# Part of five output-projection halves computed during group C's attention pairs

## The edit

For the halves 2 to 6 the five products of groups A and B are issued inside C's loop, two in one step and three in the next, into bank 0, which is otherwise used for C's mean squares. VectorE then multiplies the sum by the gate into a scratch tile and adds it to x5, one step of the loop later. After the loop these five halves start with the products of group C. The other halves, and all counts of products, stay as they were. The counts in waits on `wo_full`, `part_ready` and `wo_added` are raised by five.

```diff
+FIRST_OUT = (2, 3, 4, 5, 6)
+FIRST_PRODUCTS = {1: [(2, 0, 2)], 2: [(2, 2, 5)], 3: [(3, 0, 2)], 4: [(3, 2, 5)], 5: [(4, 0, 2)], 6: [(4, 2, 5)],
+                  9: [(5, 0, 2)], 10: [(5, 2, 5)], 11: [(6, 0, 2)], 12: [(6, 2, 5)]}
+N_FIRST_OUT = len(FIRST_OUT)
...
             if 1 <= i <= n:
                 s.append(("norm",) + pairs[i - 1])
+            s.extend(("first_out", j) for j in summed)
+            s.extend(("first",) + p for p in products.get(i, ()))
+            summed = [p[0] for p in products.get(i, ()) if p[2] == MIX["c"]]
...
-    softmax_pairs([("c", hp, t) for hp in range(H_C // 2) for t in range(5)])
+    softmax_pairs([("c", hp, t) for hp in range(H_C // 2) for t in range(5)], products=FIRST_PRODUCTS)
...
+            def out_first(step):
+
+                i, k0, k1 = step[1:]
+                t, c = divmod(i, 2)
+                c0, n = tokens(t)
+                before = SCHEDULE[:SCHEDULE.index(step)]
+                if step == first_steps[0]:
+                    pe.wait_ge(wout_in, 16)
+                    pe.wait_ge(o_free, o_uses["pv", "c", 0, 0])
+                if k0 == 0:
+                    if FIRST_OUT.index(i):
+                        pe.wait_ge(part_ready, FIRST_OUT.index(i))
+                    if ("means", 0) in before:
+                        pe.wait_ge(log_ready, 3)
+                for k in range(k0, k1):
+                    ins = mm(bank[0][0:n, :], o_t[:, k, c0:c0 + n], w_out_sb[:, k, 512 * c:512 * c + 512],
+                             start=(k == 0), stop=(k == MIX["c"] - 1), skip_group_check=True)
+                if k1 == MIX["c"]:
+                    ins.then_inc(wo_full, 1)
...
                 elif kind == "means":
                     pe.wait_ge(c_squared, key[0] + 1)
+                    pe.wait_ge(part_ready, len([st for st in SCHEDULE[:SCHEDULE.index(step)] if st[0] == "first_out"]))
...
-                        pe.wait_ge(part_ready, i - 3)
-                    for k in range(max([st[3] for st in SCHEDULE if st[0:2] == ("out", i)], default=0), KD):
+                        pe.wait_ge(part_ready, N_FIRST_OUT + i - 3)
+                    k0 = MIX["c"] if i in FIRST_OUT else 0
+                    for k in range(max([st[3] for st in SCHEDULE if st[0:2] == ("out", i)], default=k0), KD):
                         ins = mm(out_bank(i)[0:n, :], o_t[:, k, c0:c0 + n], w_out_sb[:, k, 512 * c:512 * c + 512],
-                                 start=(k == 0), stop=(k == KD - 1), skip_group_check=True)
+                                 start=(k == k0), stop=(k == KD - 1), skip_group_check=True)
...
+                elif kind == "first_out":
+                    j, (t, c) = FIRST_OUT.index(key[0]), divmod(key[0], 2)
+                    cols = slice(512 * c, 512 * c + 512)
+                    if j == 0:
+                        dve.wait_ge(x5_in, 32)
+                        dve.wait_ge(mod_in, 64)
+                    dve.wait_ge(wo_full, j + 1)
+                    v.tensor_tensor(v_t[:, j % 2, 0:512], bank[0][:, :], g1_bc[:, 0, cols], ALU.mult).then_inc(part_ready, 1)
+                    dve.wait_ge(part_ready, j + 1)
+                    v.tensor_tensor(x5[:, t, cols], x5[:, t, cols], v_t[:, j % 2, 0:512], ALU.add).then_inc(wo_added, 1)
```

More of the change, by code:

```diff
@@ L200, in make_schedule, with softmax_pairs @@
     s += [("cache", "b", 0), ("cache", "b", 1)]
-    def softmax_pairs(pairs, fill=()):
-        fill, norms = [(k, b) for k in fill for b in range(2)], []
+    def softmax_pairs(pairs, fill=(), products=()):
+        fill, norms, products, summed = [(k, b) for k in fill for b in range(2)], [], dict(products), []
         n = len(pairs)
@@ L717, in last_step @@
             return [x for x in SCHEDULE if pred(x)][-1]
+        first_steps = [x for x in SCHEDULE if x[0] == "first"]
         last_score = last_step(lambda x: x[0] == "score")
@@ L813, in wait_slot_free @@
             elif n in (2, 3):
-                eng.wait_ge(wo_full, 10)
+                eng.wait_ge(wo_full, N_FIRST_OUT + 10)
             elif n in (4, 5):
@@ L819, in wait_slot_free @@
             elif n == 7:
-                eng.wait_ge(wo_added, 10)
+                eng.wait_ge(wo_added, N_FIRST_OUT + 10)
                 eng.wait_ge(h2_ready, 5)
@@ L1183, in _ @@
             assert n_made == N_TABLES
-            pool.wait_ge(wo_full, 10)
+            pool.wait_ge(wo_full, N_FIRST_OUT + 10)
             made(g.memset(x_got[:, 0, 0:NT], 1.0))
@@ L1485, in _ @@
             for t in range(5):
-                act.wait_ge(wo_added, 2 * t + 2)
+                act.wait_ge(wo_added, N_FIRST_OUT + 2 * t + 2)
                 mean_root(t)
@@ L1780, in _ @@
                     ins.then_inc(o_full, 1)
+                elif kind == "first":
+                    out_first(step)
                 elif kind == "out":
@@ L1882, in out_product @@
                     for c in range(2):
-                        pe.wait_ge(part_ready, 5 + c)
+                        pe.wait_ge(part_ready, N_FIRST_OUT + 5 + c)
                     for k in range(KD):
@@ L1998, in _ @@
             pe.wait_ge(slot_in[0], 16)
-            pe.wait_ge(part_ready, 8)
+            pe.wait_ge(part_ready, N_FIRST_OUT + 8)
             shared_prompt(0, 0, 4)
@@ L2003, in _ @@
             pe.wait_ge(tables, N_TABLES)
-            pe.wait_ge(part_ready, 10)
+            pe.wait_ge(part_ready, N_FIRST_OUT + 10)
             for t in range(4):
@@ L2412, in add_out @@
                     i, cols = 2 * t + c, slice(512 * c, 512 * c + 512)
-                    dve.wait_ge(wo_full, i + 1)
+                    dve.wait_ge(wo_full, N_FIRST_OUT + i + 1)
                     r = slice(n * c, n * c + n) if t == 4 else slice(0, n)
@@ L2416, in add_out @@
                         .then_inc(part_ready, 1)
-                    dve.wait_ge(part_ready, i + 1)
+                    dve.wait_ge(part_ready, N_FIRST_OUT + i + 1)
                     v.tensor_tensor(x5[0:n, t, cols], x5[0:n, t, cols], part[0:n, c, :], ALU.add).then_inc(wo_added, 1)
```

## The computation

```python
oa = _sweep(sparse attention, ...)          # 4 heads of 64
ob = _sweep(stick-breaking attention, ...)  # 6 heads of 64
oc = _sweep(differential attention, ...)    # 6 heads of 64, two softmax maps each
oc = _rmsnorm(oc) * subln_diff[l] * (1.0 - lam_init)
o = jnp.concatenate([oa.reshape(b, t, W_SPARSE), ob.reshape(b, t, W_STICK), oc.reshape(b, t, W_DIFF)], axis=-1)
x = x + g1 * (o @ w_out[l])
h2 = _rmsnorm(x) * (1 + sc2) + sh2
x = x + g2 * _moe(h2, l, ...)
```

## Where the time went without the edit

| what | value |
|---|---|
| median of 3 runs | 1140.03 us (1134.94 to 1140.99) |
| the profiled execution's own time | 1137.94 us |
| its span in the trace | 1136.2 us |
| TensorE busy (share of the span) | 1011.0 us (89%) |
| VectorE busy | 465.9 us (41%) |
| ScalarE busy | 358.1 us (32%) |
| GpSimd busy | 363.8 us (32%) |
| mean granted clock of TensorE | 0.946 of full speed |

### Its profile

One profiled execution on the slowest core, in us unless ns is written; L12 is line 12 of the kernel. 1 busy time (PEld: TensorE's weight loads), 2 busy tenths in 40 slices (PEclk: granted clock), 3 DMA queues, 4 the chain that ended last, 5 costly groups with the idle time before them and its releaser, 6 DMA issues.

```text
span 1136.2 us, 23708 instructions
## 1 busy us (share of the span) xinstructions
PE 1011.0 (89%) x9215; PEld 614.3 (54%) x9215; DVE 465.9 (41%) x1174; ACT 358.1 (32%) x874; POOL 363.8 (32%) x453
## 2 busy tenths in 40 slices
PE   3899997889988997789989989999999999999674
PEld 1698896556775454444544545555555555555310
DVE  5427893046204646624543464332222222232233
ACT  4433432234324547731113222222222222222211
POOL 2233334322241024233112444443444434434100
PEclk9899999899988996789979999999999999999899
DMA  9422225555218000022018699999999989998697
GB/s 358 161 78 81 81 78 189 196 196 186 96 59 316 1 1 1 1 57 85 37 34 344 252 341 343 379 411 389 348 355 411 353 298 344 394 354 279 202 410 295
DMA packets 79807, 249.83 MB, mean 220 GB/s; under 512 B 24442, under 2 KB 24558, under 8 KB 77262
## 3 DMA queue, kind: packets, MB, share of 16 engines
q1 hardware_dynamic: 49184, 181.25, 43.3%
q0 software_dynamic: 30512, 67.07, 16.2%
HBM read 307.79 MB, written 44.27 MB: 310 GB/s over the span
## 4 chain that ended last, share of the span: by engine, by line
PE 77%; DMA 11%; DVE 3%; ACT 3%; issue 3%; POOL 2%; SPq 0%; DVEq 0%; POOLq 0%; ACTq 0%
PE bank L2088 20%; PE bank L2106 11%; PE bank L2070 5%; PE bank L1573 5%; PE bank L1574 5%; PE bank L1575 5%; PE bank L1896 4%; DMA pairs<-pair_dram 4%; PE bank L1679 2%; DMA ada_third<-in_w_ada 2%; PE bank L1601 2%; DMA w_stage<-in_w_in 2%; PE bank L1990 2%; DMA w_stage<-in_w_ada 2%; PE bank L1824 2%
## 5 line engine op out<-in xcount | busy, mean ns | idle before, releaser
L2088 PE MATMUL bank<-slot,xt 128*32 128x256 f32 x4224 | 242.0, 381 | 14.9 <-issue 13.2
L2088 PEld LDWEIGHTS bank<-slot,xt 128*32 128x32 f32 x4224 | 141.7, 110 | 130.7 <-issue 56.4
L1573 PE MATMUL bank<-h_hi,w_hi 128*128 128x288 f32 x464 | 142.3, 307 | 0.0
L1574 PE MATMUL bank<-h_lo,w_hi 128*128 128x288 f32 x464 | 139.1, 300 | 0.0
L1575 PE MATMUL bank<-h_hi,w_lo 128*128 128x288 f32 x464 | 138.8, 299 | 0.0
L2106 PE MATMUL bank<-slot,hid_t 128*32 128x512 f32 x1056 | 127.0, 598 | 0.7 <-ACT hid_t L1538 0.7
L1205 POOL DMA_INDIRECT slot<-in_w_moe,idx_w x60 | 61.5, 1026 | 144.8 <-DVE out_rows L2587 46.6
L789 POOL TENSOR_TENSOR w_lo<-w_stage,w_hi 128x1024 fp32r<-128x1024 f32 x28 | 67.1, 2395 | 106.8 <-ACT w_hi L1269 106.8
L1532 ACT ACTIVATE sg<-bank 128x128 f32<-128x128 f32 x66 | 18.3, 278 | 258.4 <-PE bank L2088 258.4
L1573 PEld LDWEIGHTS bank<-h_hi,w_hi 128*128 128x128 f32 x464 | 89.8, 194 | 12.2 <-issue 11.8
L2581 DVE TENSOR_TENSOR hid<-sg,bank 128x128 f32<-128x128 f32 x66 | 19.0, 287 | 185.4 <-issue 138.9
(11 more groups left out here) (397 smaller groups left out, 1482.5 us busy)
## 6 DMA issues: line engine op xcount, KB each, us to landing
slot<-in_w_moe SPq DMA_DIRECT2D x192, 512.0 KB, 7.3
w_stage<-in_w_ada SPq DMA_DIRECT2D x32, 512.0 KB, 5.2
pairs<-pair_dram SPq DMA_DIRECT2D x16, 1024.0 KB, 10.5
w_stage<-in_w_in SPq DMA_DIRECT2D x29, 512.0 KB, 3.6
resid<-in_w_ada SPq DMA_DIRECT2D x2, 2048.0 KB, 13.4
w_out_sb<-in_w_out SPq DMA_DIRECT2D x1, 4096.0 KB, 14.4
o_t<-in_x_t SPq DMA_DIRECT2D x4, 576.0 KB, 5.6
feat<-in_w_ada SPq DMA_DIRECT2D x1, 2048.0 KB, 17.8
```

What stands on the lines that cost most here:

```text
L1573: mm(out, hi_w, hi_x, start=first, stop=False)
L1574: mm(out, hi_w, lo_x, start=False, stop=False)
L2088: ins = mm(bank[2 + i % 2][r, 0:2 * P], xt[:, i % 2, k, r], slot_of(place_no)[:, 2 * P * k:2 * P * (k + 1)], start=(k == 0), stop=(k == KD ...
```

## A guess before measuring

The prediction took TensorE alone to set the pace after group C's loop. 19.5 us won there less 7 us lost in the loop gave 12.5 us, so 1127.5 us, between 1117 and 1136.

## Measured

New time over old: 1.0062, so slower.

| kernel | median us (range, runs) | ratio to the kernel before, 95% interval |
|---|---|---|
| before | 1136.99 (1130.84 to 1141.41, 20) | |
| changed | 1145.04 (1136.76 to 1156.21, 20) | 1.0062 [1.0041, 1.0083] |

The change made the kernel slower by 0.6%, about 7 us. The ratio is estimated without the two slowest runs of the changed kernel, which were in a slower state, and so is not quite the quotient of the medians. The profiled execution of the changed kernel took 1137.20 us, one of its fastest: group C's loop starts at 417.48 us in it, against 424.76 us before, although nothing ahead of the loop was changed. So the spans (1135.5 and 1136.2 us) are not compared here, but lengths of stages within each trace.

What follows compares the result with a forecast made beforehand.

Steps and rivals of the forecast that it cites:

- the loop's cost: In group C's loop: products and VectorE's added work, less absorbed waits and clock gain, lengthen it by about 7 us.
- Won behind the loop: After group C's loop: 25 products, 21.5 us, leave; 19 to 20 us given back before the routing, the rest TensorE waiting.
- Clock: In group C's loop: a busier TensorE holds full clock, so 45.6 us of work at about 0.71 shrinks by some 10 us.
- The failed step: In group C's loop: products before the transposes fill waits for score banks (7.1 us in all); some 6 us of 21.5 absorbed.
- The product's price: Output projections after group C's loop: 22 products of 0.86 us in 18.88 us, hence 21.5 us for the 25 moved.
- VectorE's ten operations: In group C's loop: five pairs of about 0.7 us each, partly delaying the next pair's minimum, lengthen it about 2 us.
- The adverse case: In group C's loop: clock stays near 0.71, 25 products cost 30 us, only 6 absorbed; loop grows 26 us, 1146 us.

## Review

### Why the prediction was wrong

Forecast were 19.5 us won behind group C's loop and 7 us lost in it, a gain of 12.5 us (1127.5 us); the chance given to a loss of over 0.5% was 0.08. Measured were 19.0 us won and 26.2 us lost.

The main cause: the first product of each new half is ordered in front of work that was ready, and it waits for the one spare bank, which VectorE frees only after the minimum and the norm of the same step. Four such waits, 14.8 us (11.2 in three places before products, 3.6 before the mean squares), and the half clock behind them turned the loop's cost from about 7 us into 26.2 us. With VectorE's read of the bank moved to the start of the step, and nothing else changed, the loop took 86.1 us instead of 105.6, and the kernel 0.9924 [0.9901, 0.9947] of the time before instead of 1.0062 [1.0041, 1.0083]. Of the 19.5 us between these two loops, 10.9 us were idle time of TensorE and 8.6 us the longer busy time of the same work at a lower clock.

- **Won behind the loop: 19.5 us forecast, 19.0 us measured.** TensorE's busy time there fell by 21.2 us, and it waits 2.2 us for the first tile's second norm. That chain starts late because a load of 5.9 us, which begins only after the last norm, ends just before VectorE starts; in the kernel before the same load ran under TensorE's products.
- **Clock: a busier TensorE holds its full clock, and its other work in the loop shrinks by 10 us. The direction was right, the size partly luck.** Busy time without the added products went from 59.99 us to 79.75 - 29.69 = 50.06, which is the 10 us, but at a granted clock that rose only from 0.72 to 0.82; the forecast had full clock, on 45.6 us of the loop's 60 us of work. With VectorE's read moved to the start of the step it is 71.20 - 25.90 = 45.30 us, at 0.90.
- **The failed step: "Products in front of the transposes fill the first kind of wait", 6 us absorbed.** The first kind of wait is that of the next score products for VectorE to free the score banks. TensorE's idle time in the loop did not fall by 6 us; it rose from 19.4 us (79.38 - 59.99) to 25.8 us (105.57 - 79.75). The order was read on TensorE alone: a slot in which it idled was taken as free. The slot is free only if the bank is, and the bank's reader stood in VectorE's order behind the very work that TensorE was waiting for. With the read moved ahead, idle time fell to 14.9 us, 4.5 us absorbed.
- **The product's price: 21.5 us forecast for the 25, 29.7 us of busy time measured.** It was taken from a run of products at full clock. Behind a wait two products took up to 3.78 us; with the read moved, without the waits on the bank, the 25 cost 25.9 us.
- **VectorE's ten operations: 2 us of loop expected.** No run shows them alone. With all of them present and the read at the start of the step the whole loop grew by 6.7 us, near the 7 us forecast, but its terms differ from the forecast's: products 25.9 us, other work 14.7 us less, idle time 4.5 us less.
- **The adverse case** forecast a loop 26 us longer and 1146 us, if the clock stays near 0.71 and 6 us are still absorbed. That the measured 26.2 us and 1145 us come so near is luck: the clock rose to 0.82, and the waits took the place of that loss.

The sums of busy and idle time close. Changed kernel: 29.7 for the products, less 9.9 on other work, plus 6.4 idle, is 26.2 us. With the read moved: 25.9, less 14.7, less 4.5, is 6.7 us. The stages, each from one execution, do not give every time: with the read moved the stretch behind the loop took 43.2 us, so 17.5 us won less 6.7 is 10.8 us, where the medians (1125.65 against 1133.75 us) give 8.1. No run explains the rest.

Moving the products behind the transposes instead, with the read left where it was, did not help (loop 100.2 us, ratio 1.0052 [1.0019, 1.0085]): the products still waited, 6.8 us before three of the halves, and the next scores then stood behind them. Leaving out four of every five products kept the waits of 11.2 and 3.6 us and a loop of 93.4 us, 14.0 us more than before.

### What to carry to other kernels

Before filling an engine's idle slots, ask for each inserted instruction what it waits for and where that stands in the other engine's order; a filler that waits on the engine whose slowness made the slot turns overlap into taking turns. With one spare buffer, put the reader as early in its engine's order as the data allow, one step ahead of the next writer. Compare the length of the stage and the idle time in it, not the span, when the stages ahead vary by several us from run to run.

### What the runs showed of the hardware

After a wait of TensorE of 3.0 to 4.5 us in the loop, the products behind it ran at half clock, wholly or in part. The windows view of the changed kernel shows the four stretches behind the three waits on the bank (4.54, 3.57 and 3.04 us: first, second and fourth line) and one for the logarithm (3.69 us); the third number from the end is the granted clock:

```profile
431.33:435.11 3.78, 3.78 (x5) 1.61 (x6) 0.67 (x1) 0.00 (x0) 0.00 (x0) 0.50 0.00 0
445.06:447.77 2.71, 2.71 (x5) 1.11 (x6) 0.67 (x1) 0.00 (x0) 2.18 (x2) 0.71 0.00 0
469.32:473.07 3.75, 3.75 (x5) 1.57 (x6) 1.19 (x2) 0.74 (x2) 0.00 (x0) 0.50 0.02 4
483.15:486.40 3.25, 3.25 (x5) 0.99 (x6) 0.67 (x1) 0.00 (x0) 0.00 (x0) 0.59 0.00 0
```

Two products at full clock took 1.98 us behind no wait; the eight here took 13.5 us. So four waits cost about 5.6 us more than their length in these products alone. With VectorE's read moved to the start of the step, the three pairs that had stood behind a wait on the bank took 1.98 us each at 1.00, and the pair behind the logarithm, still waited for (3.67 us), took 3.75 us at 0.50. The Trainium skill, "TensorE: Matmul & The Clock Gate", Part 1, gives two rates, half and full; the trace agrees, with 0.50 and 1.00 at the ends, and a value between is a stretch in which the clock changed: the second one began at 1.00 and ended at 0.50.

```profile
445.06:445.80 0.74, 0.74 (x2) 0.48 (x3) 0.67 (x1) 0.00 (x0) 0.69 (x1) 1.00 0.00 0
...
446.50:447.77 1.27, 1.27 (x3) 0.43 (x2) 0.00 (x0) 0.00 (x0) 0.93 (x1) 0.50 0.00 0
```
